# Old states in four column groups, added back between g chunks; new states from 96 stacked rows in one pass; q k only in masked blocks

### What does this kernel compute?

```python
def _gla_chunked(q, k, v, glog, s0):            # chunks of 64 (prompt) or 8 (sample) tokens, 4 heads
    mask = jnp.tril(jnp.ones((C, C), dtype=bool))[None, None]
    def step(s, inp):
        qc, kc, vc, gc = inp
        b = jnp.cumsum(gc, axis=1)
        b_ref = b[:, C // 2:C // 2 + 1]
        a = jnp.einsum('bihd,bjhd->bhij', qc * jnp.exp(b - b_ref), kc * jnp.exp(b_ref - b))
        a = jnp.where(mask, a, 0.0)
        o = (jnp.einsum('bhij,bjhv->bihv', a, vc)
             + jnp.einsum('bihd,bhdv->bihv', qc * jnp.exp(b), s))       # the old state's part
        b_last = b[:, -1]
        s = (jnp.exp(b_last)[..., None] * s
             + jnp.einsum('bjhd,bjhv->bhdv', kc * jnp.exp(b_last[:, None] - b), vc))   # the new state
        return s, o

h = x @ w_in                                    # q, k, v, lr, g, u, ga, gb
o = rmsnorm(o) * gla_norm_w * silu(g)
merged = sigmoid(ga) * (o @ w_branch_gla) + sigmoid(gb) * (pooled @ w_branch_pool)
x = layer_norm(alpha * x + merged @ w_out)
y = layer_norm(alpha * x + moe(x))              # 32 experts, top 4, weights of 400 MB
```

### What was edited?

The product of q with the old sample states is turned round: q is now the stationary operand (32 tokens at a time, in four column groups, one for each of four sequences) and the state the moving one. Its result goes by ScalarE into SBUF and is added into the output banks by four products with rows of the identity matrix, between the chunks of the second g product. The kv products of the two row halves alternate. klm and v_s hold three stacked parts of 32 rows for each half of the sequences (high x high, high x low, low x high), so that a new sample state takes one pass and not two. q k is computed and masked in blocks of 64 alone.

```diff
--- before.py
+++ after.py
@@ -60,7 +60,7 @@
             + [("v", j, t) for j in range(4) for t in range(3)]
             + [("a", t) for t in range(3)] + [("kt", t) for t in range(3)]
             + [x for h in range(HEADS) for x in
-               [("o", h, 0), ("o", h, 1), ("g", 2 * h), ("kv", h, 0), ("kv", h, 1), ("g", 2 * h + 1)]
+               [("os", h), ("g", 2 * h), ("kv", h, 0), ("kv", h, 1), ("o", h, 0), ("o", h, 1), ("g", 2 * h + 1)]
                + [("kvs", h, i) for i in range(4)] + [("ga", 2 * h), ("ga", 2 * h + 1), ("rms", h)]]
             + [("u", i) for i in range(4)] + [("ba", i) for i in range(8)]
             + [("pb",), ("up",), ("us",)] + [("gb", i) for i in range(6)] + [("grp", i) for i in range(4)]
@@ -94,7 +94,7 @@
 CST = {}
 NCST = 0
 for _name, _n in (("ident", 128), ("ones", 128), ("pmask", 128), ("smask", 64), ("upto", 128),
-                  ("iota64", 64), ("iota32", 32), ("bmask", B), ("rcnt", 64)):
+                  ("iota64", 64), ("iota32", 32), ("bmask", 4), ("rcnt", 64)):
     CST[_name] = (NCST, _n)
     NCST += _n
 
@@ -116,7 +116,7 @@
     put("upto", p[:, None] <= i)
     put("iota64", j + 1.0)
     put("iota32", np.arange(32))
-    put("bmask", p[:, None] % NS // L == np.arange(B))
+    put("bmask", p[:, None] % 32 // L == np.arange(4))
     t = np.arange(16)
     put("rcnt", np.concatenate([1.0 / np.minimum(2 ** (g + 1), t + 1) for g in range(4)]))
     starts = np.ones((128, HEADS, NT), np.float32)
@@ -247,6 +247,7 @@
         wlr_both = reg_r(WLR, KC * 128, KC)
         wlr_high_part, wlr_low_part = [wlr_both.rearrange("p c (r h n) -> p c r h n", h=2, n=16)[:, :, :, i, :] for i in range(2)]
         o_parts = (reg_r(VR, 8 * NT, 8), reg_r(OT, 8 * NT, 8))
+        group_mask = ar_r[0:96, CONST + CST["bmask"][0]:CONST + CST["bmask"][0] + 4]
         pg = (reg_r(QR, 4 * NT, 4), reg_r(KLT, 4 * NT, 4))
         q = reg(QR, HEADS * NT, HEADS)
         k = reg(KR, HEADS * NT, HEADS)
@@ -263,6 +264,8 @@
         bl = reg(SP, HEADS * NT, HEADS)
         at_ = reg(BB, 3 * 512, 3)
         sq = reg(QE, 2 * NT, 2)
+        old_out = sq[:, :, 0:2 * 128].rearrange("p v (g n) -> p v g n", g=2)
+        own_rows = ar[:, CONST:CONST + 160].rearrange("p (j k) -> p j k", k=40)[:, :, 0:8]
         rms = reg(RMS, NT)
         sp_st = reg(SP, 2 * 4 * DV, 2, 4)
         ss_st = [reg(SS, B * DV, B), reg(SO, B * DV, B)]
@@ -270,7 +273,8 @@
         ga = [reg(QE + (2 + i) * NT, NT) if i < 6 else reg(GA2 + (i - 6) * NT, NT) for i in range(8)]
         gb = reg(OT, 8 * NT, 8)
         klm = reg_r(KR, B * DK, B)
-        klt_s = ar_r[:, KLT + 1024:KLT + 1536]
+        klt_s = (ar_r[:, KLT + 1024:KLT + 1536],
+                 ring_r[:, XLOW:XLOW + 2, :].rearrange("p s n -> p (s n)")[:, KC * NT + 1024:KC * NT + 1536])
         v_s = [ring_r[:, XLOW:XLOW + 2, :].rearrange("p s n -> p (s n)")[:, KC * NT + 512 * i:KC * NT + 512 * (i + 1)]
                .rearrange("p (a n) -> p a n", a=2) for i in range(2)]
         po = reg(KR, 4 * NT, 4)
@@ -782,8 +787,8 @@
                 o = claim((kind, i))
                 f0 = (i % per_unit) * 128
                 for c in range(chunks):
-                    if between is not None:
-                        between(c)
+                    if between is not None and c % 2:
+                        between(c // 2)
                     for a, b in THREE:
                         last = mm(o[:, 0:NT], w[a][:, c, f0:f0 + 128], rhs[b][:, c, :],
                                   start=c == 0 and a + b == 0, stop=c == chunks - 1 and a == 1)
@@ -884,7 +889,10 @@
             for t, (t0, n) in enumerate(TILES):
                 o = claim(("a", t))
                 for h in range(HEADS):
-                    last = mm(o[0:n, h * n:(h + 1) * n], ke[:, h, t0:t0 + n], qe[:, h, t0:t0 + n], start=True, stop=True)
+                    for p0 in range(0, n, C):
+                        at = h * n + p0
+                        last = mm(o[p0:p0 + C, at:at + C], ke[:, h, t0 + p0:t0 + p0 + C], qe[:, h, t0 + p0:t0 + p0 + C],
+                                  start=True, stop=True)
                 last.then_inc(full(("a", t))[0], 1)
             for t, (t0, n) in enumerate(TILES):
                 o = claim(("kt", t))
@@ -892,28 +900,35 @@
                     last = nc.tensor.transpose(o[0:n, h * 128:(h + 1) * 128], k[:, h, t0:t0 + n], ident)
                 last.then_inc(full(("kt", t))[0], 1)
             for h in range(HEADS):
-                outs = [claim(("o", h, vc)) for vc in range(2)]
                 pe.wait_ge(ss_in[h], 16)
-
-                def old_states(vc):
-                    def one(b):
-
-                        s0 = NP + b * L
-                        mm(outs[vc][:, s0:s0 + L], ss_st[h % 2][:, b, vc * 128:(vc + 1) * 128],
-                           q[:, h, s0:s0 + L], start=b == 0, stop=False, skip_group_check=True)
-                    return one
-                weights_times("g", 2 * h, xt, between=old_states(0))
+                o = claim(("os", h))
+                for g in range(2):
+                    for j in range(4):
+                        last = mm(o[32 * j:32 * j + 32, g * DV:(g + 1) * DV], q[:, h, NP + 32 * g:NP + 32 * g + 32],
+                                  ss_st[h % 2][:, 4 * g + j, :], start=True, stop=True)
+                last.then_inc(full(("os", h))[0], 1)
+                weights_times("g", 2 * h, xt)
                 if h == 0:
                     pe.wait_ge(klt_ready, 3)
                     pe.wait_ge(v_ready, 1)
-                for half in range(2):
-                    o = claim(("kv", h, half))
-                    for c2 in range(2):
+                pair = [claim(("kv", h, half)) for half in range(2)]
+                for c2 in range(2):
+                    for half in range(2):
                         p0 = half * C
-                        last = mm(o[:, c2 * DV:(c2 + 1) * DV], klt[p0:p0 + C, c2, h * 128:(h + 1) * 128],
+                        last = mm(pair[half][:, c2 * DV:(c2 + 1) * DV], klt[p0:p0 + C, c2, h * 128:(h + 1) * 128],
                                   v[p0:p0 + C, c2, h * DV:(h + 1) * DV], start=True, stop=True)
-                    last.then_inc(full(("kv", h, half))[0], 1)
-                weights_times("g", 2 * h + 1, xt, between=old_states(1))
+                        if c2 == 1:
+                            last.then_inc(full(("kv", h, half))[0], 1)
+                outs = [claim(("o", h, vc)) for vc in range(2)]
+                pe.wait_ge(old_ready, h + 1)
+
+                def old_states(i):
+
+                    vc, g = divmod(i, 2)
+                    s0 = NP + 32 * g
+                    mm(outs[vc][:, s0:s0 + 32], old_out[:, vc, g, :], own_rows, start=g == 0, stop=False,
+                       skip_group_check=True)
+                weights_times("g", 2 * h + 1, xt, between=old_states)
                 if h == 0:
                     pe.wait_ge(at_ready, 3)
                 pe.wait_ge(sp_ready, 4 * (h + 1))
@@ -925,17 +940,15 @@
...
                 for i in range(4):
                     o = claim(("kvs", h, i))
                     for half in range(2):
-                        for a in range(2):
-                            last = mm(o[:, half * DV:(half + 1) * DV], klm[:, 2 * i + half, :], v_s[h % 2][:, a, :],
-                                      start=a == 0, stop=a == 1)
+                        last = mm(o[:, half * DV:(half + 1) * DV], klm[0:96, 2 * i + half, :], v_s[h % 2][0:96, i // 2, :],
+                                  start=True, stop=True)
                     last.then_inc(full(("kvs", h, i))[0], 1)
                 weights_times("ga", 2 * h, xt)
                 weights_times("ga", 2 * h + 1, xt)
@@ -1471,7 +1484,13 @@
                 keep_v(j)
             for t, (t0, n) in enumerate(TILES):
                 act.wait_ge(*full(("kt", t)))
-                A(klt[:, t, :] if t < 2 else klt_s[0:NS, :], bank(("kt", t))[0:n, :], ACT.Copy).then_inc(klt_ready, 1)
+                if t < 2:
+                    A(klt[:, t, :], bank(("kt", t))[0:n, :], ACT.Copy).then_inc(klt_ready, 1)
+                    continue
+                for g in range(2):
+                    for p0 in (0, 32):
+                        last = A(klt_s[g][p0:p0 + 32, :], bank(("kt", t))[32 * g:32 * g + 32, :], ACT.Copy)
+                last.then_inc(klt_ready, 1)
             act.wait_ge(klt_ready, 3)
             for t in range(2):
                 act.sem_inc(freed(("kt", t)), 1)
@@ -1481,9 +1500,17 @@
             for h in range(HEADS):
                 if h >= 2:
                     act.wait_ge(*full(("kvs", h - 2, 3)))
-                for p0 in (0, NS):
-                    last = A(v_s[h % 2][p0:p0 + NS, 0, :], v[0:NS, 2, h * DV:(h + 1) * DV], ACT.Copy)
+                own = v[0:NS, 2, h * DV:(h + 1) * DV]
+                A(v_s[h % 2][0:NS, :, :], own.unsqueeze(1).broadcast_to([NS, 2, DV]), ACT.Copy)
+                for g in range(2):
```

(38 more changed lines are left out.)

### Where does the old version spend its time?

How to read it: one execution, slowest core, us unless ns; L and a number is a source line. 1 busy time by engine, 2 the same in 40 slices (tenths; PEclk the granted TensorE clock), 3 DMA queues, 4 the chain that set the end, 5 groups by cost and what they waited for, 6 DMA issues and landing times.

```text
span 1240.8 us, 15101 instructions
## 1 busy us (share of the span) xinstructions
PE 1163.3 (94%) x6229; PEld 641.3 (52%) x6229; DVE 468.7 (38%) x811; ACT 253.4 (20%) x420; POOL 29.9 (2%) x48
## 2 busy tenths in 40 slices
PE   8999999999999997998898979989988998999995
PEld 7999999988444432443353324333433443343333
DVE  4676565665723231313132323222231322332226
ACT  4643434411201111111111111011101110110113
POOL 0000110200000000000000000000000000000001
PEclk9999999999999998999898989999998998999998
DMA  9735544691799999999999999999999999999995
GB/s 371 261 102 213 179 149 153 254 364 69 280 427 410 412 426 432 431 428 434 429 435 428 435 428 434 430 433 431 431 434 428 435 428 435 429 434 424 428 427 206
DMA packets 27242, 453.50 MB, mean 365 GB/s; under 512 B 3341, under 2 KB 3469, under 8 KB 8248
## 3 DMA queue, kind: packets, MB, share of 16 engines
q1 hardware_dynamic: 17424, 271.75, 53.0%
q10 hardware_dynamic: 5840, 167.91, 31.5%
q0 software_dynamic: 3936, 13.25, 3.2%
HBM read 446.70 MB, written 6.31 MB: 365 GB/s over the span
## 4 chain that ended last, share of the span: by engine, by line
PE 62%; DMA 30%; DVE 4%; ACT 1%; issue 1%; SPq 0%; DVEq 0%; ACTq 0%
PE bank L1161 24%; DMA ring<-in_w_gu 22%; PE bank L788 12%; PE bank L1187 11%; DMA arena<-in_w_gu 3%; PE bank L1211 3%; PE bank L1134 3%; DMA ring<-in_w_last 3%; DMA ring<-in_w_down 2%; PE bank L845 2%; PE bank L878 1%; DMA arena<-in_w_gk 1%; PE bank L937 1%; PE bank L924 1%; PE bank L857 1%
## 5 line engine op out<-in xcount | busy, mean ns | idle before, releaser
L1161 PE MATMUL bank<-ring,arena 128*64 128x512 f32 x1504 | 343.5, 611 | 40.2 <-DMA ring<-in_w_gu 40.0
L1161 PEld LDWEIGHTS bank<-ring,arena 128*64 128x64 f32 x1504 | 110.8, 141 | 250.2 <-issue 218.4
L788 PE MATMUL bank<-arena_r,ring_r 128*128 128x320 f32 x832 | 179.2, 316 | 1.4 <-DVE ring_r L1749 1.4
L1187 PE MATMUL bank<-ring,arena 128*64 128x512 f32 x752 | 171.1, 597 | 0.1
L2161 DVE SCALAR_TENSOR_TENSOR arena_r<-bank,arena,arena_r 64x512 fp32r<-64x512 f32 x62 | 46.5, 749 | 273.2 <-ACT arena_r L1619 272.8
L1161 PE MATMUL bank<-arena 128*64 128x512 f32 x544 | 127.0, 620 | 15.6 <-DMA arena<-in_w_gu 15.6
L788 PEld LDWEIGHTS bank<-arena_r,ring_r 128*128 128x128 f32 x832 | 136.2, 188 | 2.7 <-DVE ring_r L1749 1.7
L2126 DVE COPY arena<-bank 128x512 f32<-128x512 f32 x32 | 22.1, 691 | 275.7 <-PE bank L1161 275.7
L1607 ACT ACTIVATE arena<-bank 128x512 f32<-128x512 f32 x32 | 19.1, 598 | 420.2 <-PE bank L1161 420.2
L1187 PEld LDWEIGHTS bank<-ring,arena 128*64 128x64 f32 x752 | 50.5, 136 | 92.9 <-issue 89.9
L1161 PEld LDWEIGHTS bank<-arena 128*64 128x64 f32 x544 | 38.8, 143 | 92.9 <-issue 75.7
(11 more groups left out here) (309 smaller groups left out, 964.9 us busy)
## 6 DMA issues: line engine op xcount, KB each, us to landing
ring<-in_w_gu SPq DMA_DIRECT2D x24, 4096.0 KB, 23.4
ring<-in_w_down ACTq DMA_DIRECT2D x15, 4096.0 KB, 24.3
ring<-in_w_gu ACTq DMA_DIRECT2D x15, 4096.0 KB, 32.6
ring<-in_w_gu SPq DMA_DIRECT2D x16, 2048.0 KB, 13.5
ring<-in_w_mix SPq DMA_DIRECT2D x31, 1024.0 KB, 5.2
arena<-in_w_gu SPq DMA_DIRECT2D x7, 4096.0 KB, 23.3
ring<-in_w_down SPq DMA_DIRECT2D x11, 2048.0 KB, 28.8
arena<-in_w_gu SPq DMA_DIRECT2D x10, 2048.0 KB, 13.2
```

The source lines that it names most:

```text
L788: last = mm(o[:, 0:NT], w[a][:, c, f0:f0 + 128], rhs[b][:, c, :], start=c == 0 and a + b == 0, stop=c == chunks - 1 and a == 1)
L1161: last = mm(ex[i][side * CAP:(side + 1) * CAP, :], xgt[:, 2 * j + c, block * CAP:(block + 1) * CAP], w[:, c, i * D + side * 512:i * D + (s ...
L1187: last = mm(ex[4][side * CAP:(side + 1) * CAP, :], actt[:, 4 * j + c, :], w[:, c, side * 512:(side + 1) * 512], start=j == 0 and c == 0, s ...
```

### How fast was the old version?

| | |
|---|---|
| median of 3 runs | 1243.48 us |
| profiled execution's own time | 1242.72 us |
| its span in the trace | 1240.8 us |
| TensorE busy in the span | 1163.3 us (94%) |
| VectorE busy | 468.7 us (38%) |
| ScalarE busy | 253.4 us (20%) |
| chain that ended last | TensorE 62%, DMA 30%, VectorE 4% |
| 48 products of line 788 in a row | 7.06 us |
| first head: last prompt state on VectorE ends | 87.49 us |
| first head: first output product on TensorE starts | 89.11 us |
| TensorE, q k of all heads (line 887) | 2.55 us |

### What happened to the run time?

Change in run time: +0.88%.

The kernel after the change takes 1254.14 us (median of 4 runs, 1252.85 to 1254.63), the kernel before, timed beside it, 1243.56 us. The ratio is 1.0088 with a 95% interval of 1.0076 to 1.0100: slower by some 10.6 us. The profiled execution has a span of 1252.7 us, and a mean granted TensorE clock of 0.962 where before it was 0.975.

The account below looks back on a forecast made before the run. TensorE's path through the four heads, almost never idle, was taken to bound the end. Only the new-state (kvs) saving counts: 4 x 1.08 = 4.3 us, less about 1, gives 3.3 us; predicted 1240.2 us, between 1237.0 and 1242.6.

Parts of the forecast that it names:

- The old-state and new-state products get shorter: TensorE, per head: old-state products with put-backs take 1 to 1.6 us less, new-state (kvs) products 1.08 us less.
- the forecast's own terms for the old states: TensorE, per head: 3.6 us removed; sixteen new passes about 1 to 1.8 us and four put-backs some 1 us added.
- q k in blocks: about nothing: TensorE, per head: computing q k in blocks changes the time by about nothing.
- VectorE's chain keeps its length: Reciprocal to last prompt state is hardly shortened, so in three heads TensorE's savings ahead of that state become a wait.
- The first head loses 0.3 to 1 us: First head: four copies and two subtractions make VectorE's states some 2 us later, against 1.6 us in hand; 0.3 to 1 lost.
- A wait merely gives the saved time back: Four heads: old-state savings do not reach the end; only kvs behind the wait counts, 4.3 us less about 1.
- Time saved in the heads moves the end one for one: Four heads to the end: expert weights load only as the mixer frees the ring, so TensorE savings pass through fully.
- The strongest way to the other side: Each head: ScalarE's longer work also delays gates and norm by 1.5 us, eating the gain; end near 1245 us.

### Why was the prediction wrong?

The forecast was 1240.2 us, faster by 3.3; measured were 1254.1, slower by 10.6. The main cause of the loss: in each of the four heads TensorE waits 1.9 to 2.6 us for VectorE's last prompt state, and its granted clock then falls to about 0.5 for 6.5 to 10.9 us. With those waits filled by useless products the same kernel took 1238.5 us, and the first expert loads that wait for the mixer came 15.2 us sooner; with waits of 1.8 us put into three heads of the kernel before, TensorE's work unchanged, that kernel lost 12.1 us by the medians, 4.9 of them the longer waits themselves.

- *The old-state and new-state products get shorter by 1 to 1.6 and by 1.08 us a head.* Right, within 0.1 us, though the forecast's own terms for the old states make 0.8 to 1.6. The old-state passes take 1.07 us, where 1 to 1.8 had been estimated, and four put-backs about 0.85; 3.6 us went, so 1.7 are saved. Eight products of the new states take 1.19 us at full clock (with the waits filled), where sixteen took 2.16, so 1.0 is saved.
- *q k in blocks: about nothing.* Too low: 2.55 us became 1.61, a gain of 0.9 us.
- *VectorE's chain keeps its length, so what TensorE saves ahead of the output products becomes a wait.* Right, and nearly in size: 9.87 us from the reciprocal to the last state after 9.70 before, and 1.90 us of wait in heads two to four, where the forecast's 1 to 1.6 us on top of the 0.17 before make 1.2 to 1.8. With VectorE's norm of the head before moved behind the prompt states the wait fell to 0.25 us.
- *The first head loses 0.3 to 1 us.* Somewhat less as a time: VectorE's last state ended at 89.13 us and not 87.49, and the output products began at 89.27 and not 89.11, with a wait of 2.56 us ahead of them.
- *A wait merely gives the saved time back, so that only the new states count: 4 x 1.08 less about 1.* This is the step that failed. A wait was priced at its own length, as if TensorE went on after it as before. It went on at half the clock. The sum up to the first expert loads that wait for the mixer: about 11.7 us saved on TensorE (4 x 1.7, 4 x 1.0 and 0.9 for q k), 7.8 more waiting (8.3 - 0.5), 15.2 for the slow stretches, together 11.3 later; 11.5 was measured.
- *Time saved in the heads moves the end one for one.* Right, with the sign turned: from those loads to the end the kernel needs 1000.3 us, before 999.9.
- *The strongest way to the other side: ScalarE's longer work delays gates and norm, near 1245 us.* Not what happened; the norm was no later within its head: VectorE's reciprocal began 2.4 us after the second head's first product, and 2.5 us before the change. TensorE's one wait in these heads is that for VectorE's state.

The granted clock could have been read as a risk before: it was 1.00 through the heads, where the longest wait was 0.2 us, and the prediction's terms made waits of 1.2 to 1.8 us there. The trace of the kernel before holds such a case among the experts, though with a longer wait: TensorE waits 7.01 us for a load, until 485.41 us, and then runs at 0.50 up to 489 us, although it is busy. The Trainium skill, TensorE: Matmul & The Clock Gate, section "What's actually happening", says that TensorE's default is the throttled rate of 1.2 GHz and that activity releases it to 2.4 GHz. The trace agrees: after the change the clock was 1.00 from 99.0 to 118.3 us, a stretch that ends with 1.90 us of waiting, 0.54 from 118.3 to 129.2 with TensorE busy, and then 1.00 again.

### What carries over to other kernels?

Before work on TensorE is shortened, see what it waits for next: if another engine's chain sets that point, the saving becomes an idle gap, and here four gaps of 8.3 us in all cost a further 15.2 us through the clock. So shorten the other engine's chain first, or in the same change: moving VectorE's norm of the head before behind the prompt states turned a loss of 0.9% into a gain of 0.4% with the same TensorE work. Where the gap can't be closed, useless products can stand in it: here they took no time that the wait did not take already (12.3 us from the old-state products to the output products with either), and with them the kernel needs 1238.5 us and not 1254.1.

### What did the runs show of the hardware?

The clock may fall behind the wait rather than in it. In the third head after the change, TensorE ran at 0.96 from 147.8 us, where the wait ended, to 150.0, and then at 0.50 for 6.5 us although it had no idle time left; in the fourth it was 0.81 from 175.7 to 178.0 and then 0.56 to 184.8. In the second it was 1.00 for the first 0.5 us behind the wait, to 118.8, and 0.50 from 119.3. In the first head it was 0.50 from the first product behind the wait. Waits of 1.8 to 2.6 us were followed by a slow stretch in all eight cases (four after the change, three in the kernel before with the wait added, one in the kernel with the norm moved); waits of up to 0.5 us in the heads were followed by none, nor were two of 1.3 and 1.4 us near the start of the kernel before, where the clock was 1.00 from 5.2 to 72 us.
